# A hybrid encoder on one core: state-space tables built ahead in the front stage, y and the next operands loaded early

## The chip, the cores and the metric

The kernel runs on one core of a Trainium2 chip. The metric is the device time of one execution, in microseconds (us), as the median of several runs. A core has five engines that run their own instruction streams and meet at semaphores: TensorE (PE), which multiplies matrices and transposes; VectorE (DVE); ScalarE (ACT); GpSimd (POOL); and SyncE (SP), which here issues most DMAs. ScalarE issues DMAs too. SBUF is the working memory, PSUM takes TensorE's results, DRAM holds inputs, outputs and what doesn't fit.

## The reference

A trunk of two layers over 1040 tokens (16 learned ones and 1024 of input) of width 1024. Layer 0 projects the normalised tokens once and feeds two groups: attention with 8 heads, and a state-space layer with 64 groups of 16 channels, each with 64 complex states, run forwards and backwards:

```
bu = einsum('blgp,gnp->blgn', u, b_bar)            # inputs to the states
states = associative_scan(a_bar, bu)               # forwards, and reversed
y = u * d_skip + sum_dir einsum('blgn,gpn->blgp', states, c).real
y = gelu(y); y = y * sigmoid(y @ w_glu + b_glu)    # the gated linear part
h = concat([attention * silu(gate_a), y * silu(gate_b)]) @ w_out
```

Layer 1 is a chunkwise matrix memory (mLSTM) between two projections. Both layers end in a normalisation and a residual sum. All is in float32; TensorE's products are made of three products of a high and a low part (names with `_hi` and `_lo`).

## The kernel before

`trunk` runs the stages one after the other; each is a `nc.Block` in which every engine has its own program, and the next begins when all engines have come through. Within a program an engine keeps its written order, and a `wait_ge` holds everything behind it on that engine.

- `front` normalises the tokens, turns them so that features lie on partitions, and makes 36 projection units of 128 columns in the order u0..u7, k0 v0 k1 v1, then q, a, b for each of the 8 heads (a and b are the two SiLU gates). A unit is 72 matmuls (L1059): 8 tiles, 3 products, 3 pieces of columns. SP loads weights (L1038), GpSimd splits them (L1048, L1050) into one of three buffers, ScalarE takes u, k, v and q out of PSUM, VectorE normalises q and k (L1570 to L1579) and multiplies the gates (L1587). TensorE's step for a unit waits until the unit two before it has been read from the bank. VectorE also makes the state-space parameters here: `B`, `C`, and the powers `pw_in`, `pw_out` of the transition for 8 positions. ScalarE stores each u unit with one DMA (L1319).
- `s5_states` builds, for each batch of 8 groups, a table from `pw_in` and `B` with `complex_table` (six VectorE operations, L702 to L708), turns it on TensorE and multiplies it with u. A block of 8 positions is taken as one step, so 130 steps remain. Its SP loads u with 8 DMAs a batch (L738).
- `heads` runs attention on TensorE, ScalarE and VectorE while GpSimd runs the scan over the 130 steps (`s5_scan`).
- `s5_outputs` makes y, again in 8 batches of 8 groups. For a batch n: VectorE copies B into two halves (L896, L897) and builds the output table from `pw_out` and `C`, in two halves of six operations (L702 to L710). `lags(n)` on TensorE multiplies it with B (L937, L940), which gives the response over lags; VectorE copies that into `kt` (L914 to L918); SP spreads it with 8 small DMAs into `toe` (L873, "windows"). ScalarE and GpSimd gather the states from `Z` into `rhs` (L988, L976), SP loads u (L864). `mix(n)` on TensorE then adds three products for each group (L957, L959), ScalarE takes them out with GELU (L1000) and stores them to DRAM with 8 DMAs (L1004). TensorE's order is lags(0), lags(1), then lags(n+2), mix(n) for each n. Four PSUM banks take the outputs. The stage ends when the stores have landed.
- `s5_glu` loads the y tiles (L1931) and w_glu, splits y into a high part (ScalarE, L1964) and a low part (VectorE, L1986), weights on GpSimd (L280, L281), multiplies (L293), applies the sigmoid (L1971) and the gate (L1993, L1997), and stores into `cat`.
- `project_rows` multiplies `cat` with w_out: SP loads weight tiles (L382) and x (L376), ScalarE makes the high parts (L530, L521), VectorE and GpSimd the low parts (L601, L445), TensorE multiplies (L454). Weight tile 2 is loaded when GpSimd has finished with tile 0.

The rest (`conv_gates`, `mlstm_z`, `ogate`, a second `project_rows`) is layer 1.

Of the kernel before, what the change touches and what calls it, by code (L numbers as in the profile page):

```python
# [18 lines left out]
D = 1024  # L19
L = 1040  # L20
# [82 lines left out]
def trunk(nc, a, out):  # L103
    outer = ExitStack()
    Stage.finished = []
    with outer:
# [3 lines left out]
        def dram(name, *shape, dtype=F32):  # L110
            return nc.dram_tensor(f"{name}_d", shape, dtype).ap()
        d = dict(
            res=dram("res", L, D), part=dram("part", NT, P, D), u=dram("u", G, GP, T, CH), y=dram("y", G, GP, T, CH),
# [6 lines left out]
        constants(nc, top, a, c)  # L120
        with ExitStack() as even:
            se = Stage(nc, even)
            t = s5_tensors(se)
            kr = se.sb("k_hi", [P, KV, L], F32R), se.sb("k_lo", [P, KV, L], F32R)
# [5 lines left out]
            t["Z"] = se.sb("Z", [P, CH + 1, 2, G])  # L130
            s5_states(nc, c, d, t)
            heads(nc, c, d, kr, vt, t)
            s5_outputs(nc, c, d, t, vt)
        s5_glu(nc, a, c, d)
        with ExitStack() as with_h:
            sh = Stage(nc, with_h)
            h = [sh.sb(n, [P, KC, L], F32R) for n in ("h_hi", "h_lo")]
            project_rows(nc, a, d, c, a["w_out_even"], d["cat"], 0, ROWS, h=h)
            units, count = odd_units()
            weights = UnitWeights(nc, sh, [2 if kind in "qk" else KC for kind, _, _ in units] + [KC] * (4 * KC - 2))  # L140
            hs, sz0 = sh.sb("hs", [P, NT, MV]), sh.sb("sz0", [P, 2, L])
# [4 lines left out]
            ogate(nc, a, c, d, h, weights, len(units), sz0)  # L146
        project_rows(nc, a, d, c, a["w_out_odd"], d["hh"], 1, LAST_ROWS, out=out)

# [159 lines left out]
for _m in (112, 112, 128, 112, 112, 128, 112, 112, 112):  # L308
    ROWS.append((sum(n for _, n in ROWS), _m))
LAST_ROWS = [(META + i * P, P) for i in range((L - META) // P)]  # L310
# [12 lines left out]
def project_rows(nc, a, d, c, w_out, cat, layer, tiles, out=None, h=None):  # L323
# [9 lines left out]
    with stage(nc) as s:  # L333
        x = h if more else [s.sb(n, [P, HK, L], F32R) for n in ("x_hi", "x_lo")]
        w = [s.sb(n, [P, HK, D], F32R) for n in ("w_hi", "w_lo")]
        wr = s.sb("w_raw", [P, 2, D])
        xr = s.sb("x_raw", [P, HK, W])
# [7 lines left out]
        wl = [s.sem(f"w_loaded{b}") for b in range(2)]  # L345
        wh_done, wl_done, w_used = s.sem("w_hi_done"), s.sem("w_lo_done"), s.sem("w_used")
        xl = [s.sem(f"x_loaded{b}") for b in range(NQ)]
# [20 lines left out]
        with nc.Block() as block:  # L368
            @block.sync
            def _(sp):  # L370
# [275 lines left out]
def s5_tensors(s):  # L646


    t = {}
    t["B"] = s.sb("B", [P, 2, G, GP])  # L650
    t["C"] = s.sb("C", [P, 3, G, GP])
    t["pw_in"] = s.sb("pw_in", [P, T, 2, G])
    t["pw_out"] = s.sb("pw_out", [P, T, 2, G])
    t["step"] = s.sb("step", [P, 4, G])
    t["skip"] = s.sb("skip", [P, G])
    return t
# [36 lines left out]
def complex_table(nc, do, out, tmp, pw, x, sign, groups=GB):  # L693

    v, tt = nc.vector, nc.vector.tensor_tensor
# [9 lines left out]
    do.free(tt(tmp[:, 0], p(0), y(1), ALU.mult))  # L705
    do(tt(tmp[:, 1], p(1), y(0), ALU.mult))
    if sign > 0:
        return tt(out[:, 1], tmp[:, 0], tmp[:, 1], ALU.add)  # L708
    flat = [z.rearrange("p g s q -> p (g s q)") for z in (out[:, 1], tmp[:, 0], tmp[:, 1])]
    return v.scalar_tensor_tensor(flat[0], flat[1], -1.0, flat[2], ALU.mult, ALU.subtract)  # L710


def s5_states(nc, c, d, t):

    with stage(nc) as s:
# [13 lines left out]
        uv = d["u"].rearrange("g p s c -> s p g c")  # L729
        with nc.Block() as block:  # L730
            @block.sync
            def _(sp):
                for n in range(G // GB):
                    if n >= 2:
                        sp.wait_ge(loaded[n % 2], 16 * T * (n // 2))
                    g = slice(n * GB, (n + 1) * GB)
                    for j in range(T):
                        sp.dma_start(us[j * GP:(j + 1) * GP, g, :], uv[j][:, g, :]).then_inc(loaded[n % 2], 16)  # L738

            @block.vector  # L740
            def _(dve):
                do = Steps(dve, steps)
                do.free(nc.vector.memset(t["Z"][:, 0, :, :], 0.0))
                with do.loop(G // GB // 2, 12) as i:
                    for b in range(2):
# [4 lines left out]
                        do(complex_table(nc, do, table[:, b], tmp,  # L750
# [5 lines left out]
            def _(pe):  # L756
# [3 lines left out]
                for nb in range(G // GB):  # L760
# [11 lines left out]
                    pe.wait_ge(loaded[b], 16 * T * (nb // 2 + 1))  # L772
# [52 lines left out]
def s5_outputs(nc, c, d, t, vt):  # L825
# [6 lines left out]
    with stage(nc) as s:  # L832
# [5 lines left out]
        tmp = t["pw_in"][:, :, :, :].rearrange("p e q g -> p (e q g)").rearrange(  # L838
            "p (n h s f) -> p n h s f", n=2, h=GB // 2, s=T)
        kt = s.sb("kt", [GP, GB, K])  # L840
# [7 lines left out]
        built = s.sem("table_built")  # L848
# [4 lines left out]
        y_stored = [s.sem(f"outputs_stored{b}") for b in range(2)]  # L853
        steps = s.sem("dve_steps")
        uv = d["u"].rearrange("g p s c -> s p g c")
        yv = d["y"].rearrange("g p s c -> s p g c")
        with nc.Block() as block:
            @block.sync
            def _(sp):
                def load_u(n):  # L860
                    if n >= 2:
                        sp.wait_ge(done, (n - 1) * GB)
                    for j in range(T):
                        sp.dma_start(us[j * GP:(j + 1) * GP, n % 2, :, :],  # L864
                                     uv[j][:, n * GB:(n + 1) * GB, :]).then_inc(u_loaded[n % 2], 16)

                def windows(n):
# [3 lines left out]
                    for j in range(T):  # L871
                        off = (T - 1 - j) * GP
                        sp.dma_start(toe[j * GP:(j + 1) * GP, n % 2, :, :],  # L873
                                     kt[:, :, off:off + P]).then_inc(windowed[n % 2], 16)
                load_u(0)
                load_u(1)
                windows(0)
                windows(1)
                for n in range(2, NB):
                    load_u(n)  # L880
                    windows(n)
# [2231 lines left out]
```

## Time and profile before

| | |
|---|---|
| runs of the kernel before | 2755.52, 2761.51, 2766.86 us; median 2761.51 |
| the profiled execution, its own time | 2767.62 us |
| its span, first to last instruction | 2765.8 us, 40593 instructions |
| busy | PE 2509.6 (91%), DVE 1379.3 (50%), ACT 1015.8 (37%), POOL 1104.6 (40%) |
| DMA | 328.30 MB in 272199 packets, mean 119 GB/s |
| mean granted clock of TensorE | 0.959 |

The rows further down are from that one execution. Times count from the first instruction. PE is TensorE's matmuls, PEld its weight loads, SPq and ACTq are DMA issues on those engines. A row of the timeline gives start, duration, engine, line, operation, the tiles (written <- read), shape and count, and in brackets the idle time before it and who ended it. A merged row of several instructions spans from the first start to the last end.

### The profile page before, as it was taken

How to read it: one execution, taken by the hardware profiler on the slowest of the kernel's cores; microseconds unless marked ns; L12 is line 12 of the kernel's file. 1: busy time of each engine (PE TensorE's matmuls, PEld its weight loads, DVE VectorE, ACT ScalarE, POOL GpSimd, SP SyncE). 2: the span in 40 equal slices, each digit the busy share in tenths (PEclk: the TensorE clock that was granted, in tenths of full speed). 3: DMA queues.
4: the chain of work that ended last, by engine and by line, in shares of the span. 5: the costliest groups of instructions: out<-in, count | busy, mean ns of one | idle time of the engine just before them, and what ended most of it. 6: DMA issues, size and time to landing. Idle time of an engine off the chain costs nothing. (4 is left out here: it accounts for less than half of the span.)

```text
span 2765.8 us, 40593 instructions
## 1 busy us (share of the span) xinstructions
PE 2509.6 (91%) x15206; PEld 2169.5 (78%) x15206; DVE 1379.3 (50%) x2092; ACT 1015.8 (37%) x2146; POOL 1104.6 (40%) x1114
## 2 busy tenths in 40 slices
PE   6999998789996859799799999899998899999798
PEld 5988887678885658677588888777777689999687
DVE  6554334767776925414554453555555542222314
ACT  4232221766674332223223223356556420000331
POOL 3444441077674224402153553443343255554320
PEclk9999999989998879999899999999999899999899
DMA  6323332401101563445423343452533265442544
GB/s 165 109 69 108 106 101 77 66 25 48 47 31 39 102 158 118 141 156 159 118 89 127 116 155 119 135 178 93 172 126 131 84 231 174 141 140 93 184 167 152
DMA packets 272199, 328.30 MB, mean 119 GB/s; under 512 B 46068, under 2 KB 220814, under 8 KB 270870
## 3 DMA queue, kind: packets, MB, share of 16 engines
q1 hardware_dynamic: 236150, 247.62, 29.9%
q10 hardware_dynamic: 35872, 78.26, 7.6%
q8 instruction: 118, 1.93, 0.3%
q14 instruction: 59, 0.48, 0.1%
HBM read 212.75 MB, written 103.55 MB: 114 GB/s over the span
## 5 line engine op out<-in xcount | busy, mean ns | idle before, releaser
L1048 POOL TENSOR_TENSOR w_hi<-w_raw,ones 128x512 fp32r<-128x512 f32 (+1 forms) x232 | 282.1, 1216 | 775.6 <-PE r L1059 341.2
L1059 PE MATMUL r<-h_lo,w_hi 128*128 128x264 f32 (+1 forms) x1200 | 395.5, 330 | 7.4 <-PEq L2437 7.4
L1059 PE MATMUL r<-h_hi,w_lo 128*128 128x264 f32 (+1 forms) x1200 | 386.8, 322 | 0.0
L1059 PE MATMUL r<-h_hi,w_hi 128*128 128x264 f32 (+1 forms) x1200 | 386.2, 322 | 0.0
L1050 POOL TENSOR_TENSOR w_lo<-w_raw,w_hi 128x512 fp32r<-128x512 f32 (+1 forms) x232 | 343.3, 1480 | 18.2
L1059 PEld LDWEIGHTS r<-h_lo,w_hi 128*128 128x128 f32 x1200 | 226.9, 189 | 28.9 <-issue 9.9
L1059 PEld LDWEIGHTS r<-h_hi,w_hi 128*128 128x128 f32 x1200 | 227.0, 189 | 21.3 <-issue 2.4
L1059 PEld LDWEIGHTS r<-h_hi,w_lo 128*128 128x128 f32 x1200 | 226.8, 189 | 17.6
L445 POOL TENSOR_TENSOR w_lo<-w_raw,w_hi 128x512 fp32r<-128x512 f32 x64 | 86.9, 1384 | 212.2 <-ACT w_hi L521 212.0
L1749 PE MATMUL o<-v,prob 116*116 116x129 f32 (+1 forms) x1296 | 166.1, 274 | 0.3 <-ACT prob L1799 0.3
L1059 PE MATMUL x<-h_lo,w_hi 128*128 128x264 f32 (+1 forms) x432 | 156.1, 361 | 6.9 <-POOL w_lo L1050 6.9
L1749 PEld LDWEIGHTS o<-v,prob 116*116 116x116 f32 (+1 forms) x1296 | 158.3, 180 | 3.9 <-ACT prob L1799 0.5
L815 POOL TENSOR_TENSOR scan<-Z,step 128x256 f32<-128x256 f32 x130 | 96.4, 742 | 153.1 <-POOLq L186 109.0
L1059 PE MATMUL z<-h_lo,w_hi 128*128 128x264 f32 (+1 forms) x384 | 147.2, 383 | 6.8 <-PEq L186 4.7
L1059 PE MATMUL x<-h_hi,w_lo 128*128 128x264 f32 (+1 forms) x432 | 140.1, 324 | 0.0
L1059 PE MATMUL x<-h_hi,w_hi 128*128 128x264 f32 (+1 forms) x432 | 139.9, 324 | 0.0
L3042 DVE TENSOR_TENSOR buffer<-buffer 128x1040 f32<-128x1040 f32 x16 | 25.6, 1603 | 217.0 <-ACT buffer L3016 217.0
L1059 PE MATMUL z<-h_hi,w_hi 128*128 128x264 f32 (+1 forms) x384 | 128.0, 333 | 0.0
L1059 PE MATMUL z<-h_hi,w_lo 128*128 128x264 f32 (+1 forms) x384 | 127.7, 333 | 0.0
L1059 PE MATMUL r<-xc_hi,w_lo 128*128 128x264 f32 (+1 forms) x384 | 123.3, 321 | 0.0
L1059 PE MATMUL r<-xc_lo,w_hi 128*128 128x264 f32 (+1 forms) x384 | 123.2, 321 | 0.0
L1059 PE MATMUL r<-xc_hi,w_hi 128*128 128x264 f32 (+1 forms) x384 | 123.1, 321 | 0.0
(372 smaller groups left out, 6236.2 us busy)
## 6 DMA issues: line engine op xcount, KB each, us to landing
w_raw<-in_w_in_even SPq DMA_DIRECT2D x72, 256.0 KB, 2.9
w_raw<-in_w_in_odd SPq DMA_DIRECT2D x64, 256.0 KB, 3.4
w_raw<-in_w_ogate SPq DMA_DIRECT2D x64, 256.0 KB, 2.8
v_d<-vs ACTq DMA_DIRECT2D x8, 1152.0 KB, 4.2
us<-u_d SPq DMA_DIRECT2D x128, 65.0 KB, 3.2
xc_d<-xc ACTq DMA_DIRECT2D x8, 1040.0 KB, 6.5
qk_d<-qk ACTq DMA_DIRECT2D x16, 520.0 KB, 2.7
sz_d<-sz SPq DMA_DIRECT2D x8, 1040.0 KB, 6.8
```

The source lines that it names most:

```text
L445: nc.gpsimd.tensor_tensor(w[1][:, at % HK, cols], wr[:, at % 2, cols], w[0][:, at % HK, cols].bitcast(F32), ALU.subtract).then_inc(wl_done, 1)
L815: do(tt(tmp[:, :, :, :], now.broadcast_to([P, 2, 2, G]), t["step"][:, :, :].rearrange("p (o q) g -> p o q g", o=2), ALU.mult))
L1048: self.nc.gpsimd.tensor_tensor(hi, raw, one, ALU.mult).then_inc(self.hi_done, 1)
L1050: self.nc.gpsimd.tensor_tensor(lo, raw, hi.bitcast(F32), ALU.subtract).then_inc(self.split, 1)
L1059: ins = self.nc.tensor.matmul(bank[:, 0:n], w[:, u % self.buffers, k, :], z[:, off:off + n], start=(first and k == 0 and w is self.hi and ...
L1749: last = nc.tensor.matmul(o_slot(w)[0:m, :], sb[0:kn, n % NB, k, i * m:(i + 1) * m], vt[0:kn, k, g, :], start=(k == 0), stop=(k == NT - 1))
L3042: do(v.tensor_tensor(og[:, b, :], og[:, b, :], cz[:, b, :], ALU.mult))
```

## The change

Tables. The output tables are no longer built in `s5_outputs`. `front` builds them after gate products, 16 half tables of 4 groups (`build`), into a small buffer, and SP stores them to DRAM (`tab`, 8 MB). `s5_outputs` loads a whole table (1 MB) per batch. `complex_table` ends in a tensor_tensor for both signs and takes -C from the third plane of `C`.

u. It is stored as [T, GP, G, CH], with 8 DMAs a unit in place of one, and read back with one DMA a batch in place of 8, in both state-space stages.

Outputs. B is set apart for batches 0 and 1 first, and GpSimd's gathers wait for that. `kt` has two buffers. TensorE runs lags(0) to lags(3) ahead of mix(0). ScalarE issues half of the first windows, and of the last batch's stores SP issues the odd four. The stage no longer waits for its stores.

y. While the outputs run, SP loads finished y tiles 0 to 3 back into the memory of the keys and 4 and 5 into that of `C`; `s5_glu` loads only 6 and 7.

The next operands. A `room` below all stages of layer 0 holds B, the powers and so on, and later the first weight and x tiles of `project_rows`, which `s5_glu`'s SP loads at the end of its program. `hs` and `sz0` of layer 1 lie in it as well.

```diff
@@ trunk
-            res=..., u=dram("u", G, GP, T, CH), y=dram("y", G, GP, T, CH),
+            res=..., u=dram("u", T, GP, G, CH), y=dram("y", G, GP, T, CH),
+            tab=dram("tab", G // GB, P, 2, 2, GB // 2 * T * GP),
+        room = low.sb("room", [P, 2 * D + KC * FIRST_COLS])
+        given = dict(w=room[:, 0:2 * D]..., x=room[:, 2 * D:]..., w_loaded=..., x_loaded=..., y_loaded=..., y_stored=...)
+            given["y"] = [keys[:, j // 2, j % 2, :] for j in range(4)]
+            given["y"] += [spare[:, j * L:(j + 1) * L] for j in range(2)]
...
@@ project_rows, SP
-                load_w(0)
-                load_x(0, 0, 0)
-                load_w(1)
-                for q in range(1, NQ):
-                    load_x(0, 0, q)
+                if not given:
+                    load_w(0)
...
@@ complex_table
-    do.free(tt(tmp[:, 0], p(0), y(1), ALU.mult))
+    do.free(tt(tmp[:, 0], p(0), y(1 if sign > 0 else 2), ALU.mult))
     do(tt(tmp[:, 1], p(1), y(0), ALU.mult))
...
+    return tt(out[:, 1], tmp[:, 0], tmp[:, 1], ALU.add if sign > 0 else ALU.subtract)
@@ s5_states, SP
-                    for j in range(T):
-                        sp.dma_start(us[j * GP:(j + 1) * GP, g, :], uv[j][:, g, :]).then_inc(loaded[n % 2], 16)
+                    sp.dma_start(us[:, g, :], uv[:, g, :]).then_inc(loaded[n % 2], 16)
@@ s5_outputs, SP
+                def load_table(n):
+                    if n >= 4:
+                        sp.wait_ge(done, (n - 3) * GB)
+                    sp.dma_start(table[:, n % 4]..., d["tab"][n]...).then_inc(tab_loaded[n % 4], 16)
+                for n in range(2):
+                    load_table(n)
+                    load_u(n)
+                load_table(2)
+                load_table(3)
+                windows(0, range(0, T, 2))
                 windows(1)
+                def load_y(n):
+                    sp.wait_ge(y_stored[n % 2], 16 * T * (n // 2 + 1))
+                    if n >= 4:
+                        sp.wait_ge(lag, 2 * NB)
+                    sp.dma_start(given["y"][n], ydone[n]).then_inc(given["y_loaded"][n], 16)
                 for n in range(2, NB):
-                    load_u(n)
                     windows(n)
+                    load_u(n)
+                    if n + 2 < NB:
+                        load_table(n + 2)
+                    if n >= 3:
+                        load_y(n - 3)
+                load_y(NB - 3)
+                sp.wait_ge(y_copied, NB * GB)
+                for j in range(1, T, 2):
+                    sp.dma_start(yv[j][:, G - GB:G, :], ys[...]).then_inc(y_stored[(NB - 1) % 2], 16)
@@ s5_outputs, VectorE
-                tables(0)
+                do(v.memset(apart[:, :, :, :, :], 0.0))
+                set_b_apart(0)
+                set_b_apart(1)
                 for n in range(1, NB):
-                    tables(n)
+                    if n >= 2:
+                        set_b_apart(n)
                     lags(n - 1)
@@ s5_outputs, TensorE
-                            pe.wait_ge(built, 2 * n + h + 1)
+                            pe.wait_ge(set_apart, n + 1)
+                            pe.wait_ge(tab_loaded[n % 4], 16 * (n // 4 + 1))
-                lags(0)
-                lags(1)
+                for n in range(4):
+                    lags(n)
@@ s5_outputs, GpSimd and ScalarE
+                gp.wait_ge(set_apart, 2)
-                    for j in range(T):
+                    for j in range(0, T, 2 if n == NB - 1 else 1):
                         act.dma_start(yv[j][:, n * GB:(n + 1) * GB, :], ...).then_inc(y_stored[b], 16)
                 gather(1)
+                act.wait_ge(lag_copied, 2)
+                for j in range(1, T, 2):
+                    act.dma_start(toe[j * GP:(j + 1) * GP, 0, :, :], kt[0:GP, :, off:off + P]).then_inc(windowed[0], 16)
-                for b in range(2):
-                    act.wait_ge(y_stored[b], 16 * T * (NB // 2))
@@ front
+    for n in range(NX):
+        made_after[gates[max(n - 1, 0)]].append(n)
+                def store_tables(u):
+                    for n in made_after[u]:
+                        sp.wait_ge(tabled, n + 1)
+                        sp.dma_start(d["tab"][n // 2, :, :, n % 2, :], tabs[n % 2]...).then_inc(tab_stored[n % 2], 16)
+                    if u - 5 in gate_at:
+                        store_tables(u - 5)
-                            act.dma_start(uv[u], st[:, b, :, :]).then_inc(u_stored[b], 16)
+                            for g in range(GB):
+                                act.dma_start(uv[u * GB + g], st[g * GP:(g + 1) * GP, b, :, :]).then_inc(u_stored[b], 16)
+                def build(n):
+                    if n >= 2:
+                        dve.wait_ge(tab_stored[n % 2], 16 * (n // 2))
+                    do(complex_table(nc.vector, do, tabs[n % 2]..., ttmp, t["pw_out"]..., t["C"][:, :, half, :], -1, HG))
+                    dve.sem_inc(tabled, 1)
                     if kind in "ab":
                         gate(u)
+                        for one in made_after[u]:
+                            build(one)
@@ s5_glu, SP
-                for j in range(KC):
-                    sp.dma_start(yin[:, j, :, :], yv[j]).then_inc(yl[j], 16)
+                for j in range(KC - 2, KC):
+                    sp.wait_ge(given["y_stored"][j % 2], 16 * T * (KC // 2))
+                    sp.dma_start(late[:, j % 2, :], yv[j]).then_inc(yl[j], 16)
...
+                for b in range(2):
+                    sp.dma_start(given["w"][:, b, :], w_out[b]).then_inc(given["w_loaded"][b], 16)
+                for q in range(4):
+                    sp.dma_start(given["x"][:, k, :], cat[:, k, 0:FIRST_COLS]).then_inc(given["x_loaded"][q], 16)
```

## Rows read from the trace of the kernel before

**Rows 1.** Busy time in stretches: us, then PE, PEld, DVE, ACT, POOL (x instructions), clock, DMA.
```profile
20.50:476.40 455.90, 445.10 (x2750) 397.77 (x2748) 230.28 (x262) 134.24 (x233) 183.39 (x141) 1.00 0.35 101
476.40:548.20 71.80, 51.46 (x640) 45.15 (x640) 57.53 (x49) 48.59 (x96) 0.00 (x0) 0.88 0.49 61
...
870.20:917.00 46.80, 24.03 (x193) 16.45 (x193) 44.15 (x67) 8.80 (x5) 8.64 (x4) 0.69 0.25 45
917.00:1019.10 102.10, 82.34 (x705) 70.85 (x704) 60.46 (x96) 39.36 (x76) 24.71 (x12) 0.90 0.53 106
1019.10:1050.00 30.90, 14.82 (x73) 11.57 (x73) 20.11 (x9) 16.27 (x8) 10.79 (x8) 0.73 0.62 223
```

**Rows 2.** Waits from 870 to 1019: us in total, times, longest.
```profile
PE lag_zero L937 <- DVEq L905: 15.5, 1, 15.5
```

**Rows 3.** Groups by line and shape from 870 to 1019: busy us, mean ns.
```profile
L704 DVE TENSOR_TENSOR tab<-pw_in 128x512 f32<-128x512 f32 x16 | 11.1, 692 | 0.6
```

**Rows 4.** Timeline of TensorE: first lags at the lower clock, later lags, outputs.
```profile
882.91 0.29 PE L937 MATMUL lag_zero<-C,B 128*16 128x16 f32 x4 [15.53 <-DVEq L905]
...
884.15 0.29 PE L937 MATMUL lag_zero<-C,B 128*16 128x16 f32 x4
...
922.56 0.27 PE L937 MATMUL lag_zero<-C,B 128*16 128x16 f32 x4
...
928.66 0.49 PE L957 MATMUL yp<-us,toe 128*128 128x130 f32 x2
...
933.68 0.61 PE L959 MATMUL yp<-rhs,tab 128*128 128x130 f32 x4
```

**Rows 5.** DMA issues: times, KB each, median us to landing.
```profile
qk<-qk_d SPq DMA_DIRECT2D x8, 1040.0 KB, 5.0
...
v__316<-v_d SPq DMA_DIRECT2D x4, 1152.0 KB, 10.7
```

**Rows 6.** Timeline of ScalarE in the outputs stage: evictions, stores, gathers.
```profile
917.97 0.28 ACT L1000 ACTIVATE v<-yp 128x130 f32<-128x130 f32 x1 [38.93 <-PE yp L959]
...
958.47 0.74 ACT L1000 ACTIVATE v<-yp 128x130 f32<-128x130 f32 x4
...
962.07 3.81 ACTq L1004 DMA_DIRECT2D y_d<-v  x8
965.92 3.90 ACT L988 ACTIVATE rhs<-Z 64x1040 f32<-64x1040 f32 x2 [3.88 <-issue]
...
1007.96 0.79 ACT L1000 ACTIVATE v<-yp 128x130 f32<-128x130 f32 x4 [5.34 <-issue]
...
1013.24 3.70 ACTq L1004 DMA_DIRECT2D y_d<-v  x8
```

**Rows 7.** Timeline of SP: the windows of one batch.
```profile
953.49 5.56 SPq L873 DMA_DIRECT2D toe<-kt  x8
```

**Rows 8.** The gated linear stage's start: SP, VectorE, TensorE, GpSimd; line L1986 (min/median/max).
```profile
1019.14 2.05 SPq L264 DMA_DIRECT2D w_raw<-in_w_glu  x4
...
1029.88 2.33 DVE L1986 TENSOR_TENSOR y_lo<-y_in,y_hi 128x1040 fp32r<-128x1040 f32 x1 [37.80 <-ACT y_hi L1964]
...
1032.37 1.21 PE L293 MATMUL r<-y_lo,w_hi 128*128 128x264 f32 x3 [19.48 <-DVE y_lo L1986]
...
1030.39 2.97 POOL L281 TENSOR_TENSOR w_lo<-w_raw,w_hi 128x512 fp32r<-128x512 f32 x1
...
L1986 DVE TENSOR_TENSOR y_lo<-y_in,y_hi x8: 2172/2298/3217, 1029.9 to 1046.2; 128x1040 fp32r<-128x1040 f32 x8
```

**Rows 9.** The output projection's start: SP, ScalarE, TensorE.
```profile
1136.77 0.34 SPq L382 DMA_DIRECT2D w_raw<-in_w_out_even  x1
...
1141.93 0.50 ACT L530 ACTIVATE h_hi<-x_raw 128x352 fp32r<-128x352 f32 x1 [10.70 <-DMA x_raw<-cat_d]
...
1143.52 2.87 PE L454 MATMUL slot<-w_hi,h_hi 128*112 128x512 f32 x6 [13.55 <-ACT w_hi L521]
```

**Rows 10.** Timeline of VectorE in the front: a normalisation after a head's gates.
```profile
410.50 1.74 DVE L1570 TENSOR_TENSOR work<-work,scratch 128x1040 f32<-128x1040 f32 x1 [11.09 <-ACT work L1327]
```

More of the change, by code:

```diff
@@ L120, in trunk @@
         constants(nc, top, a, c)
+        below = outer.enter_context(ExitStack())
+        low = Stage(nc, below)
+        room = low.sb("room", [P, 2 * D + KC * FIRST_COLS])
+        given = dict(w=room[:, 0:2 * D].rearrange("p (b n) -> p b n", b=2),
+                     x=room[:, 2 * D:].rearrange("p (k m) -> p k m", k=KC),
+                     w_loaded=[low.sem(f"w_loaded{b}") for b in range(2)],
+                     x_loaded=[low.sem(f"x_loaded{b}") for b in range(4)],
+                     y_loaded=[low.sem(f"y_loaded{j}") for j in range(KC)],
+                     y_stored=[low.sem(f"outputs_stored{b}") for b in range(2)])
         with ExitStack() as even:
             se = Stage(nc, even)
-            t = s5_tensors(se)
-            kr = se.sb("k_hi", [P, KV, L], F32R), se.sb("k_lo", [P, KV, L], F32R)
+            t = s5_tensors(se, room)
+            keys = se.sb("keys", [P, 2, KV, L])
+            kr = keys[:, 0, :, :].bitcast(F32R), keys[:, 1, :, :].bitcast(F32R)
+            given["y"] = [keys[:, j // 2, j % 2, :] for j in range(4)]
+            spare = t["C"][:, :, :, :].rearrange("p q g n -> p (q g n)")
+            given["y"] += [spare[:, j * L:(j + 1) * L] for j in range(2)]
             vt = se.sb("v", [P, NT, KV, HD + 1])
@@ L129, in trunk @@
                 front(nc, a, c, d, h, t, kr, vt)
[L130 to L134, printed above, removed]
+            with ExitStack() as with_z:
+                t["Z"] = Stage(nc, with_z).sb("Z", [P, CH + 1, 2, G])
+                s5_states(nc, c, d, t)
+                heads(nc, c, d, kr, vt, t)
+                s5_outputs(nc, c, d, t, vt, given)
+            s5_glu(nc, a, c, d, given)
         with ExitStack() as with_h:
@@ L146, in trunk @@
             ogate(nc, a, c, d, h, weights, len(units), sz0)
+        below.close()
         project_rows(nc, a, d, c, a["w_out_odd"], d["hh"], 1, LAST_ROWS, out=out)
@@ L320, in load_rows, with project_rows @@
     return 16
-def project_rows(nc, a, d, c, w_out, cat, layer, tiles, out=None, h=None):
+def project_rows(nc, a, d, c, w_out, cat, layer, tiles, out=None, h=None, given=None):
     HK, SL, HQ = KC, 3, 2
@@ L643, in _, with s5_tensors @@
                         lower(t - 1)
-def s5_tensors(s):
+def s5_tensors(s, room):
     t = {}
-    t["B"] = s.sb("B", [P, 2, G, GP])
+    t["B"] = room[:, 0:2 * G * GP].rearrange("p (q g n) -> p q g n", q=2, g=G)
+    at = 2 * G * GP
+    for name in ("pw_in", "pw_out"):
+        t[name] = room[:, at:at + 2 * T * G].rearrange("p (e q g) -> p e q g", e=T, q=2)
+        at += 2 * T * G
+    t["step"] = room[:, at:at + 4 * G].rearrange("p (n g) -> p n g", n=4)
+    t["skip"] = room[:, at + 4 * G:at + 5 * G]
+    t["left"] = room[:, at + 5 * G:]
     t["C"] = s.sb("C", [P, 3, G, GP])
[L652 to L655, printed above, removed]
     return t
@@ L690, in load_matrices, with complex_table @@
                           a["ssm_c_" + part][r].rearrange("(k g) q n -> (g q) k n", k=KC)).then_inc(given["c_loaded"], 16)
-def complex_table(nc, do, out, tmp, pw, x, sign, groups=GB):
-    v, tt = nc.vector, nc.vector.tensor_tensor
+def complex_table(eng, do, out, tmp, pw, x, sign, groups=GB):
+    v, tt = eng, eng.tensor_tensor
     def p(q):
@@ L887, in _, with set_b_apart @@
                 f, r = slice(0, NS), slice(NS, P)
-                do.free(v.memset(apart[:, :, :, :, :], 0.0))
-                do(v.tensor_tensor(diag[:, :, :], t["skip"][0:GP, :].unsqueeze(2).broadcast_to([GP, G, GP]),
-                                   c["ident"][0:GP, 0:GP].unsqueeze(1).broadcast_to([GP, G, GP]), ALU.mult))
-                def tables(n):
+                def set_b_apart(n):
                     g = slice(n * GB, (n + 1) * GB)
@@ L1099, in front @@
     ready = (3, 7, 9)
+    HG = GB // 2
+    NX = 2 * G // GB
+    made_after = {u: [] for u in gates}
+    for n in range(NX):
+        made_after[gates[max(n - 1, 0)]].append(n)
     def made_at(u, p):
```

141 lines of the change are left out of this document (79 added, 62 removed).

## The prediction

> **What bounds the kernel now.** First the busy time by stretches, cut where the first DMA or instruction of each stage starts [rows 1]. The front (20.5 to 476.4) is TensorE's: 445.1 of 455.9 us busy at full clock. The states stage (476.4 to 548.2) is paced by VectorE, 57.5 of 71.8 us. The outputs stage splits in two: up to 917.0, when TensorE starts the first output, VectorE is busy 44.2 of 46.8 us; after that nothing is full (TensorE 82.3 of 102.1, granted clock 0.90). The gated linear stage opens with 30.9 us in which TensorE has 14.8. Then the waits: TensorE idles 15.5 us for the first table at the start of the outputs stage [rows 2]. One half table is six VectorE operations of 0.69 us [rows 3], so 16 halves are 66 us. These are the stretches that the change touches; stages from the second half of the output projection on see only code of the same shape.
>
> **Outputs: the start.** S is 870.2. Before, tables(0) and tables(1) stand ahead of the first lags on VectorE, and the first output matmul comes at S+46.8 [rows 4]. After, a table is a 1 MB load. The nearest loads land in 5.0 us and, two behind each other, in 10.7 [rows 5]; I take 5.0, because the first table is the first DMA of its stage with nothing ahead. The other new gate, the two copies of B, follows one memset and is done sooner, as GpSimd's gathers now wait for it. In lags(0) the first groups come 1.24 us apart at the lower clock, later ones 0.76 ((928.66-922.56)/8) [rows 4]; with five slow ones, as now, it takes 8.5. Lags 0 to 3 now run in one go: 8.5 + 3 x 6.1 = 26.8. VectorE's copies of a half fit into the half that follows, and each next table has 6 us. First output at S+32 instead of S+46.8: **14.8 us** (9 if the table takes 10.7; 20 if it were there at once).
>
> **Outputs: the cycle.** Before, seven cycles from the first eviction (917.97) to the last (1007.96) take 90.0 us, 12.9 each [rows 6]. Without the tables, 8.3 us a batch, VectorE drops out. ScalarE remains: 3.6 of evictions, 3.8 for eight store issues, 3.9 for two gathers, 11.35 from 958.47 to 969.82 [rows 6]; none of these is removed. TensorE needs 6.1 of lags and 5.6 of outputs [rows 4], 11.7. SP's chain is as long: window issues 5.6 [rows 7], 0.9 for the loads of u and the table, 5.0 until it lands, 11.5, and each starts with an end of outputs. Three chains of 11.35 to 11.7 that hand over to each other: I take 12.0 for the middle four cycles. Around them: cycle 0 is paced by TensorE, 5.3 + 3.8 + 3.9 = 13.0. In cycle 1 TensorE has filled its four banks and gone idle while ScalarE stores, so it resumes at the lower clock; such an eviction of eight took 1007.96 to 1013.24, 5.3 [rows 6], again 13.0. Cycle 6 has the same stall and no gather, 9.1. Sum 13.0 + 13.0 + 48.0 + 9.1 = 83.1, **6.9 us** less (9.5 at 11.35; nothing at the old 12.9).
>
> **Outputs: the end.** From the last store's issue to the next stage's first DMA 5.9 us pass (1013.24 to 1019.14) [rows 6, 8]: 3.7 of issue, then landing. Four issues on each of two engines are 1.85, nobody waits for the landing, about 1 for the barrier: **3.0 us** (2 to 4). SP waits for the last eviction and has only these four behind it.
>
> **Gated linear stage.** y for k = 0 to 5 now lies in SBUF; y 6 and 7 are asked for behind four weight loads, 2.1 us of issue, and are needed 12 us in (6 of ScalarE's splits, 16.27/8 each [rows 1]). ScalarE can begin as the stage starts. But see what VectorE and GpSimd do there. GpSimd's last operation, issued at 1030.39, ends at 1033.36, 2.97 us, and only 1.15 of it lies after VectorE's subtraction (1029.88 to 1032.21); the next subtraction then takes 3.2 where the shortest took 2.17 [rows 8]. They ran one after the other; the first subtraction, 2.33, shows the least of it. Before, GpSimd had seven of its eight splits behind it when y arrived; after, all eight fall among the eight subtractions. Together they need 18 + 9 us either way, and that begins some 3 us into the stage either way, before with the first weights, after with ScalarE's first split. So TensorE's first unit, which needs the last subtraction, ends about 30 us into the stage as before (30.9): **1 us**, between 0 and the 9 that ScalarE's earlier start would allow. The Trainium skill (SBUF — State Buffer, "Who interferes with whom") says that a VectorE operation with two SBUF inputs and a GpSimd operation that reads SBUF exclude each other for whole instructions. By that rule the gain here is the 1 us; by the first subtraction's row alone it would be up to 9.
>
> **Output projection.** The first two weight tiles and x tiles are loaded while the stage before still computes. Stage start 1136.77, ScalarE's first split 1141.93, TensorE's first matmul 1143.52 after 13.55 idle [rows 9]. ScalarE now starts at the barrier: 5.2 less, and the chain behind it (split, GpSimd's low part, the load of weight 2 that waits for that) moves along: **5 us** (3 to 5.2). The six DMAs, 2.4 MB, go out after SP's last gate load, two units before the stage ends; SP has nothing behind them.
>
> **Costs taken at nothing.** Front: 16 builds, 66 us, on a VectorE that is busy 230 of 456 us [rows 1]. A build follows a gate product; the next normalisation comes 11.09 us after the last product [rows 10], a build is 4.2, or 9 if GpSimd's four splits alternate with it. Behind a build waits the other gate's product, which TensorE needs one unit (11.6 us) later. If that cover goes, each build shows in full: 67 us. The builds are bounded below by 0, as TensorE leaves no gap to win. Table stores stand in SP's queue behind weight loads two units ahead of their use. Eight u stores for one cost ScalarE 3.8 instead of 0.5 a unit [rows 6]; it is busy 134 of 456 us, and TensorE asks for the bank a unit later; uncovered, 8 x 3.3 = 27. States: eight loads for 64, SP's issue only; VectorE sets the pace there, so 0 (at most 1). The y reloads run on SP behind windows and tables, 0.4 us each; late, they would cost the next cycle that much.
>
> **Sum.** 14.8 + 6.9 + 3.0 + 1 + 5 = 30.7. The profiled execution took 2767.6 (span 2765.8), so 2736.9; it lies 6.1 above the median of the three runs, 2761.5, so a median of about **2731**.
>
> **Rivals.**
> 1. Exclusion doesn't bind in the gated linear stage (or GpSimd's splits go first in a bunch): 8 more, 2723. For: the first y_lo took only 2.33 [rows 8]. Against: the 2.97 and 3.2 behind it.
> 2. The cycle doesn't shorten: table, window and store traffic share the DMA engines, busy 0.53 already [rows 1], with 16 MB of tables added in stores and loads, and each table gates lags. The gain is 14.8 + 3 + 1 + 5 = 24, or 18 if the first table takes 10.7: 2738 to 2744.
> 3. Slower: the builds surface in the front. Place: the gate products of a head. It decides from the point where a build holds VectorE past TensorE's next need of that bank, over 7 us late. Price 67 - 31 = 36: 2798. For: VectorE's waits are then shared with GpSimd. Against: the 11 us gaps and two banks.
> 4. The change doesn't do what it says: TensorE, with more idle at the banks, runs lags and outputs mostly at the lower clock (granted 0.69 in the first stretch now [rows 1]), and becomes the bound: 1.24/0.76 times 6.1 + 5.6 is 19 a batch, 158 with the load ahead for the stage's 149 now; 9 lost there, 6 gained behind it, 2764.
>
> **How the numbers follow.** Forecast 0.55 (2724 to 2738), rival 1 0.15, rival 2 0.20, rival 3 0.04, rival 4 0.06. All gains at their best (20, 9.5, 4, 9, 5.2) give 47.7, 2714; all at their worst (9, 0, 2, 0, 3) 14, 2747; the runs of before lie 5 around their median. Range 2716 to 2746. A measurement tells 0.5%, 13.8 us: faster (under 2747.7) 0.90, same 0.06 (rival 4 and the end of rival 2), slower 0.04.
>
> **What would show it.** Right: first output matmul 32 us into the stage; VectorE idle in it; ScalarE's evict, store, gather back to back in the middle cycles at 11.4 to 12; the next stage's first DMA 25 us earlier; y_lo operations of about 3.3 alternating with splits; TensorE's first matmul of the projection 2 us after the stage starts; TensorE without gaps in the front. Wrong: TensorE waiting for table loads in each cycle, y_lo at 2.2 throughout, or waits of TensorE on gate products before 476.

## The result, and the profile after

The changed kernel takes 2747.19 us (median of five runs, 2745.50 to 2751.28) against a median of 2761.51: ratio 0.9957, 95% interval 0.9940 to 0.9973, so 0.4% faster. One of the five runs of the kernel before took 3652.64 us, far off the other four (2755.52 to 2766.86), and the ratio leaves it out. The forecast was 2731, in a range from 2716 to 2746. A second series beside other kernels gave 2746.18 and the same ratio, 0.9957 (0.9939 to 0.9974). The sign was right, but the gain is 14.3 us between the medians and about 12 by the ratio, near the 13.8 that the prediction called measurable, where the sum had 30.7. The profiled execution took 2746.78 us, span 2745.0, mean granted clock 0.967 (0.959 before).

The stretches of [rows 1], cut at the same events, in the changed kernel (us, then PE, PEld, DVE, ACT, POOL busy, granted clock, DMA share, GB/s):

```profile
20.50:476.80 456.30, 444.08 (x2750) 396.73 (x2748) 326.57 (x358) 133.78 (x233) 197.83 (x141) 1.00 0.42 120
476.80:548.00 71.20, 51.82 (x640) 45.50 (x640) 57.53 (x49) 48.86 (x96) 0.00 (x0) 0.88 0.20 61
868.90:901.50 32.60, 27.64 (x264) 19.66 (x265) 15.57 (x36) 8.84 (x5) 8.61 (x4) 0.84 0.65 195
901.50:1006.80 105.30, 74.40 (x635) 65.22 (x633) 13.11 (x32) 37.80 (x76) 23.17 (x12) 0.92 0.69 169
1006.80:1041.40 34.60, 18.07 (x83) 16.04 (x84) 20.16 (x9) 17.05 (x9) 26.23 (x10) 0.66 0.36 117
```

Read it against [rows 1]. The front is as long as before although VectorE carries 96 more us in it. The outputs stage needs 32.6 us to its first eviction; before, the first came 47.8 us into the stage (870.2 to 917.97). But from there to the stage's end it is 105.3 us where it was 101.2, with VectorE all but idle (13.1 busy) and nobody else full. And the gated linear stage's opening has grown: GpSimd is busy 26.2 us with ten instructions, where eight took 10.8.

By events the account closes. First eviction 15.2 earlier relative to the stage, seven batches 7.6 longer (97.6 against 90.0), end of the stage 3.6 shorter, gated linear stage 2.2 longer (113.1 against 111.0), entry into the projection 5.1 shorter: 14.0, and 1.3 were won ahead of the outputs stage. So the projection's first matmul comes at 1128.24 instead of 1143.52, 15.3 earlier. Another 1.3 lie in the rest of that layer, up to SP's first load of the next (1356.01 against 1372.61). The profiled spans differ by 20.8; the remaining 4.2 arise in the second layer, where the change only moves two buffers. Nothing here explains them; the profiled run of before lay 6.1 above its median.

One batch in the middle of the changed outputs stage, ScalarE and then SP (timeline):

```profile
932.68 0.74 ACT L1036 ACTIVATE v<-yp 128x130 f32<-128x130 f32 x4
...
936.29 6.67 ACTq L1040 DMA_DIRECT2D y_d<-v  x8
943.00 3.89 ACT L1024 ACTIVATE rhs<-Z 64x1040 f32<-64x1040 f32 x2 [6.75 <-issue]
...
946.79 0.75 ACT L1036 ACTIVATE v<-yp 128x130 f32<-128x130 f32 x4
...
936.02 6.83 SPq L888 DMA_DIRECT2D toe<-kt  x8
```

ScalarE waits for nothing but TensorE's next output, some tenths of a microsecond each: evictions 3.6, store issues 6.67, copies 3.9, 14.1 in all. That is the back-to-back chain that the prediction described, with one link grown: the same eight store issues took 3.81 in [rows 6]. SP's row says what changed beside them. Its eight windows start at 936.02, with the stores; in the kernel before SP first issued eight u loads there, and its windows came when the stores were out. The windows too have grown, 6.83 against the 5.56 of [rows 7].

The start of the gated linear stage (GpSimd, VectorE, then TensorE; the brackets are idle time before, and who ended it):

```profile
1010.88 1.16 POOL L297 TENSOR_TENSOR w_hi<-w_raw,ones 128x512 fp32r<-128x512 f32 x1 [28.25 <-DMA w_raw<-in_w_glu]
1012.11 2.96 POOL L298 TENSOR_TENSOR w_lo<-w_raw,w_hi 128x512 fp32r<-128x512 f32 x1
1015.03 15.06 POOL L297 TENSOR_TENSOR w_hi<-w_raw,ones 128x512 fp32r<-128x512 f32 x1
...
1009.09 9.97 DVE L2068 TENSOR_TENSOR y_lo<-keys,y_hi 128x1040 fp32r<-128x1040 f32 x4 [35.89 <-ACT y_hi L2046]
1018.95 4.50 DVE L2068 TENSOR_TENSOR y_lo<-C,y_hi 128x1040 fp32r<-128x1040 f32 x2
1023.31 4.00 DVE L2068 TENSOR_TENSOR y_lo<-y_in,y_hi 128x1040 fp32r<-128x1040 f32 x2
1027.18 2.06 DVE L2075 TENSOR_TENSOR out<-gate,keys 128x1040 f32<-128x1040 f32 x1
...
1015.13 1.23 PE L310 MATMUL r<-y_lo,w_hi 128*128 128x264 f32 x3 [11.03 <-POOL w_lo L298]
1031.48 1.24 PE L310 MATMUL r<-y_lo,w_hi 128*128 128x264 f32 x3 [8.20 <-POOL w_lo L298]
```

GpSimd's third split takes 15.06 us instead of about 1.1 and ends at 1030.1, one microsecond after VectorE has finished its last difference and its first product. TensorE is idle for 11.0 us (8.4 of them within the stage, which starts at 1006.77) and 8.2 us until GpSimd's low parts come; in [rows 8] it waited for VectorE's y_lo.

### The profile page after: what moved, and what is told of

It is laid out like the page before. It is cut to its first block and busy times, and to the rows that moved or that the text cites. A ratio compares the mean times of both kernels' runs of the same rounds, so it can differ in the third digit from the quotient of the medians.

```text
span 2745.0 us, 40557 instructions
## 1 busy us (share of the span) xinstructions
PE 2496.6 (91%) x15206; PEld 2160.5 (79%) x15206; DVE 1397.3 (51%) x2092; ACT 1012.8 (37%) x2146; POOL 1130.7 (41%) x1114
## 5 line engine op out<-in xcount | busy, mean ns | idle before, releaser
L1085 POOL TENSOR_TENSOR w_hi<-w_raw,ones 128x512 fp32r<-128x512 f32 (+1 forms) x232 | 289.6, 1248 | 759.7 <-PE r L1096 326.4
L1087 POOL TENSOR_TENSOR w_lo<-w_raw,w_hi 128x512 fp32r<-128x512 f32 (+1 forms) x232 | 350.3, 1510 | 18.2
L833 POOL TENSOR_TENSOR scan<-Z,room 128x256 f32<-128x256 f32 x130 | 96.4, 741 | 152.7 <-POOLq L749 108.6
L3098 ACT ACTIVATE buffer<-r,cols_a 128x264 f32<-128x264 f32 (+1 forms) x42 | 23.1, 550 | 269.8 <-PE r L1096 265.3
```

What stands on the lines that cost most here:

```text
L833: do(tt(tmp[:, :, :, :], now.broadcast_to([P, 2, 2, G]), t["step"][:, :, :].rearrange("p (o q) g -> p o q g", o=2), ALU.mult))
L1085: self.nc.gpsimd.tensor_tensor(hi, raw, one, ALU.mult).then_inc(self.hi_done, 1)
L1087: self.nc.gpsimd.tensor_tensor(lo, raw, hi.bitcast(F32), ALU.subtract).then_inc(self.split, 1)
L3098: nc.scalar.activation(og[:, o % 2, off:off + m], src, ACT.Sigmoid, bias=c["col"]("b_ogate", o)).then_inc(read, 1)
```

## The experiments

Theory: SP's window copies, now in flight beside ScalarE's stores, make the store issues longer, and this is the whole loss in the batches; and in the gated linear stage VectorE's differences keep GpSimd from the splits. Rivals: the other new traffic (tables, wide u loads, y reloads) slows the issues; the differences themselves set the pace. In what follows "seven batches" is the time from the first eviction of batch 0 to that of batch 7.

**e1_hold_windows.** In SP's loop, with a semaphore that ScalarE raises behind its eight stores:

```
 def windows(n, ...):
     sp.wait_ge(lag_copied, 2 * n + 2)
+    if n >= 2: sp.wait_ge(issued, n - 1)
...
-    windows(n)
     load_u(n); load_table(n + 2); load_y(n - 3)
+    windows(n)
```

> SyncE issues the eight window copies of a batch only after ScalarE has issued the eight y stores of the batch two before; u, table and y loads go ahead of them. Theory (window copies issued at the same moment slow the store issues): eight store issues fall from 6.6 back to about 3.8 us, a batch takes 11.3 to 11.8 us instead of 13.95, seven batches 80 to 83 us instead of 97.6, the time about 2731 (16 less than 2747). Rival 1 (the table, u and y traffic of the same moment slows them): the issues stay at 6.4 to 7 us and the time at 2745 to 2750. Rival 2 (the held windows come too late): the issues fall to 3.8, but TensorE then waits for windows and a batch stays at 13 us or more.

Measured: 2733.87 us (four runs, 2731.39 to 2736.56), ratio to the kernel before 0.9900 (0.9871 to 0.9928); 13 us less than the changed kernel. SP and ScalarE around one batch's stores:

```profile
945.11 0.33 SPq L881 DMA_DIRECT2D us<-u_d  x1
945.48 0.43 SPq L897 DMA_DIRECT2D tab<-tab_d  x1
945.95 0.43 SPq L911 DMA_DIRECT2D keys<-y_d  x1
949.54 5.92 SPq L891 DMA_DIRECT2D toe<-kt  x8
...
945.42 4.01 ACTq L1043 DMA_DIRECT2D y_d<-v  x8
949.56 3.90 ACT L1027 ACTIVATE rhs<-Z 64x1040 f32<-64x1040 f32 x2 [4.17 <-issue]
```

The eight issues take 4.01 beside a u load, a 1 MB table and a y reload that start with them: the rival's traffic is all there, and the issues are nearly as short as before the change (4.0 to 4.2 in five of the seven batches, 5.4 and 4.9 in batches 1 and 6). The middle batches take 11.5 to 11.7. Seven batches come to 86.4, not 80 to 83: batches 0, 1 and 6 kept 13.1, 15.6 and 11.2. In batches 1 and 6 TensorE idles 6.05 and 5.17 us ahead of the second half, until ScalarE has emptied a bank, and then runs at the lower clock. The first row is such a stretch, granted clock 0.53; the second lies in a middle batch, 1.00 (columns as in [rows 1], then GB/s):

```profile
914.00:921.00 7.00, 6.14 (x32) 5.85 (x32) 0.00 (x0) 2.41 (x9) 0.51 (x1) 0.53 0.48 68
...
942.00:946.00 4.00, 4.00 (x41) 3.62 (x39) 0.00 (x0) 1.64 (x7) 0.86 (x1) 1.00 0.79 152
```

**e2_no_tables.**

```
-    if n + 2 < NB:
-        load_table(n + 2)
...
-    pe.wait_ge(tab_loaded[n % 4], 16 * (n // 4 + 1))
+    pe.wait_ge(tab_loaded[n % 4], 16)
```

> The four table loads of batches 4 to 7 (1024 KB each) are left out, so that those batches compute with the tables of batches 0 to 3; all else stays, the windows at the stores' moment too. Theory: the eight store issues stay at 6.4 to 7 us, a batch at 13.5 to 14, since the windows are still there. Rival (general DMA traffic): the issues of batches 2 to 5, beside which the tables were issued, fall to about 4 us and a batch to about 11.5.

Measured: 2753.38 us in a single run. ScalarE and SP in a batch with no table in flight:

```profile
966.80 7.76 ACTq L1038 DMA_DIRECT2D y_d<-v  x8
...
966.53 6.81 SPq L888 DMA_DIRECT2D toe<-kt  x8
973.38 1.18 SPq L880 DMA_DIRECT2D us<-u_d  x1
974.61 0.45 SPq L908 DMA_DIRECT2D keys<-y_d  x1
```

Beside the windows the issues stay at 6.6 to 7.8, and seven batches take 104.2. The tables are not the cause.

**e8_half_windows.** From batch 2 on each window copy leaves out four of the eight groups, which are then computed with old windows:

```
+    few = GB if n < 2 else GB // 2
-    sp.dma_start(toe[rows, n % 2, :, :], kt[..., :, off:off + P])
+    sp.dma_start(toe[rows, n % 2, 0:few, :], kt[..., 0:few, off:off + P])
```

> The changed kernel, but the windows of batches 2 to 7 carry the first four of the eight groups only (the other four are computed with windows of an earlier batch): as many copies at the same moment, each half as large. Theory in its first form (what the copies move slows the store issues): eight store issues take 4.5 to 5.5 us instead of 6.6. Second form (their number, eight issues by SyncE at the same moment, slows them): still 6.3 to 7 us.

Measured: the six store issues of batches 0 to 5 take 4.98, 5.12, 5.58, 5.74, 4.97 and 4.85, mean 5.2: half of the way from 6.6 to 3.8. Seven batches take 88.9, the time of a single run is 2738.09. The number of copies is the same, so it is what they carry that counts; a copy has half as many bytes and half as many 512-byte rows, and the run does not tell these two apart. The fifth batch, ScalarE and SP:

```profile
959.53 4.97 ACTq L1041 DMA_DIRECT2D y_d<-v  x8
...
959.26 5.12 SPq L889 DMA_DIRECT2D toe<-kt  x8
```

Size does not decide alone, though. In the kernel before, the stores of [rows 6] went out beside eight u loads of the same size as the windows, and took 3.81. The issues of the outputs stage there (times, KB each, median us to landing):

```profile
us<-u_d SPq DMA_DIRECT2D x64, 65.0 KB, 2.9
...
toe<-kt SPq DMA_DIRECT2D x64, 64.0 KB, 2.6
```

The loads come from DRAM; the windows are read from SBUF, as the stores are, and written to SBUF. No run puts copies of one kind in place of the other, so what it is in the windows that counts stays open.

**e6_old_windows_first.** The kernel before, with one exchange:

```
 for n in range(2, NB):
+    windows(n)
     load_u(n)
-    windows(n)
```

> The kernel before with one pair of lines exchanged: SyncE issues the eight windows of a batch ahead of the eight u loads, as the changed kernel does. Theory: in each batch where the lags are copied by the time the stores begin, the windows now go out beside them, and eight store issues take 6 to 7 us instead of 3.8 (where VectorE's tables make the windows late by some us, 4.5 to 6); seven batches take 95 us or more instead of 90. Rival (the slow issues belong to something else that the change brought, such as the wide u loads or the y reloads): the issues stay at 3.7 to 4.0 us.

Measured: 2763.8 us in a single run (2757.70 for the kernel before, one run beside it). The store issues now depend, batch by batch, on where the windows fall (ScalarE, then SP):

```profile
933.86 6.09 ACTq L1004 DMA_DIRECT2D y_d<-v  x8
...
960.24 3.74 ACTq L1004 DMA_DIRECT2D y_d<-v  x8
...
935.23 5.94 SPq L873 DMA_DIRECT2D toe<-kt  x8
941.21 3.92 SPq L864 DMA_DIRECT2D us<-u_d  x8
...
962.63 5.58 SPq L873 DMA_DIRECT2D toe<-kt  x8
```

Where the windows start 1.4 us into the stores, these take 6.09; where they come 2.4 us behind the stores' start, 3.74. So the slow issues need nothing else of the change. Seven batches took 92.7, not the 95 expected, as only four of the eight store issues were hit hard (5.98, 6.09, 5.21, 6.69).

**e3_y_in_glu.** All eight y tiles are loaded in the gated linear stage:

```
-    if n >= 3:
-        load_y(n - 3)
-load_y(NB - 3)
...
-for j in range(KC - 2, KC):
-    sp.wait_ge(given["y_stored"][j % 2], 16 * T * (KC // 2))
+for j in range(KC):
+    sp.wait_ge(given["y_stored"][j % 2], 16 * T * (j // 2 + 1))
```

> The finished y tiles are loaded in the gated linear stage, all eight, instead of six of them during the outputs. Theory: in the outputs nothing changes (store issues 6.4 to 7 us, seven batches 97 to 98 us); in the gated linear stage GpSimd's first eight splits run before VectorE's differences as in the kernel before, none takes over 4 us, and the stage takes about 111 us instead of 113, so that the time is 2743 to 2747, not slower. Rival 1 (the reload's traffic slows the store issues): the seven batches fall below 92 us. Rival 2 (as forecast, the early tiles are worth something in the gated linear stage): the stage takes 114 us or more, the time is 2748 to 2752.

Measured: 2744.60 us (2743.12 to 2748.73), ratio 0.9943 (0.9925 to 0.9961), no slower than the changed kernel. Store issues beside windows 6.6 to 6.8, seven batches 98.6: the reload costs the outputs nothing. The gated linear stage takes 110.5 us, as before the change (111.0), where the changed kernel took 113.1 and, in `after_again`, 112.1. GpSimd was held up here too, 17.94 us, but by then it was at its eighth split, which the first unit doesn't need:

```profile
1021.35 17.94 POOL L298 TENSOR_TENSOR w_lo<-w_raw,w_hi 128x512 fp32r<-128x512 f32 x1
```

So the expectation that no split takes over 4 us was wrong, the one on the stage was right. Loading y during the outputs, one of the parts of the change, brings nothing by itself.

**e4_split_first.**

```
 for j in range(KC):
     dve.wait_ge(hid, j + 1)
+    if j == 1: dve.wait_ge(weights.split.sem, 6)
...
+    if i == 0 and b == 0: dve.wait_ge(weights.split.sem, 8)
     do(nc.vector.tensor_tensor(out[:, b, :] ..., ALU.mult))
```

> In the gated linear stage VectorE waits, after its first difference, until GpSimd has split the first weight unit, and ahead of its first product of gate and y until the second unit is split. Theory (VectorE's differences keep GpSimd's split waiting, and TensorE waits for the split): no split of the first unit takes over 4 us, TensorE's waits for w_lo of 11.0 and 8.2 us fall to under 4 each, the first sigmoid starts about 27 to 29 us after the stage's start instead of 34.7, the stage takes 106 to 108 us instead of 113, the time is about 2741. Rival (the differences themselves set the pace, TensorE then waits for y_lo as long): first sigmoid 33 us or more after the start, the time 2746 to 2750.

Measured: the stage takes 109.1 us instead of 113.1, the first sigmoid comes 30.6 after its start instead of 34.7; a gain of 4, not the 5 to 7 expected. The time, 2746.96 (2739.94 to 2747.43), doesn't resolve this alone; its profiled run spent 3 us more in the seven batches (100.5). GpSimd, then TensorE:

```profile
1018.86 1.04 POOL L297 TENSOR_TENSOR w_hi<-w_raw,ones 128x512 fp32r<-128x512 f32 x1
1019.97 2.98 POOL L298 TENSOR_TENSOR w_lo<-w_raw,w_hi 128x512 fp32r<-128x512 f32 x1
1022.91 2.90 POOL L297 TENSOR_TENSOR w_hi<-w_raw,ones 128x512 fp32r<-128x512 f32 x1
1025.90 3.06 POOL L298 TENSOR_TENSOR w_lo<-w_raw,w_hi 128x512 fp32r<-128x512 f32 x1
...
1016.59 1.23 PE L310 MATMUL r<-y_lo,w_hi 128*128 128x264 f32 x3 [9.35 <-POOL w_lo L298]
1021.85 1.24 PE L310 MATMUL r<-y_lo,w_hi 128*128 128x264 f32 x3 [2.29 <-DVE y_lo L2070]
```

TensorE's second wait for a split (8.2) is gone, the first (9.35) is the load of the weights and the first splits, and in between it now waits for y_lo, 5.0 in five pieces: for the part of the gain that did not come, the rival holds.

**after_again** and **e5_both** (e1 and e4 together).

> The changed kernel as it is, once more beside the others of this call. It should come to 2745 to 2751, ratio 0.994 to 0.997 to the kernel before; in its outputs stage the eight store issues of a batch should again take 6.4 to 7.1 us and seven batches 97 to 100 us, since every run with the windows at the stores' moment has shown that.

Measured: 2746.18 us (2744.27 to 2748.40); store issues 6.5 to 7.6, seven batches 101.8, a little more than expected, mostly because the evictions of batches 1, 4 and 6 took 3.5 longer together.

> Both edits together: windows held until the stores are issued, and the first weight units split ahead of VectorE's differences. Theory: the held windows were worth 13 us (2733.9 against 2747.2), the order of splits and differences 4.1 us by the trace (first y_hi to first sigmoid 30.4 us instead of 34.5), they lie in different stages and add up: about 2730 (2726 to 2733), ratio to the kernel before 0.986 to 0.990. Rival: the 4.1 us of the gated linear stage are given back later and the time stays at 2733 to 2736.

Measured: 2729.94 us (2726.93 to 2733.55), ratio 0.9903 (0.9886 to 0.9920). Seven batches 83.9, first sigmoid 29.1 after the stage's start, stage 107.6. In the trace both gains are there, each in its stage. The times do not show that they add up: 2729.94 is what was expected, but the ratio 0.9903 is no lower than the 0.9900 of e1, and the intervals overlap.

**e7_gather_dve.** As e5, and the copies for rows 0 to 63 move from ScalarE's loop to VectorE's:

```
-    nc.scalar.activation(rhs[rows, n % 2, :, q, :], t["Z"][...], ACT.Copy)
+    v.tensor_copy(rhs[rows, n % 2, :, q, :], t["Z"][...])
```

> As both edits together, and the copies of the states that ScalarE makes for each batch (3.8 to 3.9 us) are made by VectorE, which is idle for most of this stage. Theory (after the hold ScalarE's chain of evictions, stores and copies bounds the first and the last two batches, TensorE the middle ones at 11.6 us each): the middle batches stay at 11.4 to 11.8 us, batches 0, 1 and 6 lose 3 to 4 us each and TensorE waits less than 3 us ahead of them, the time is 2717 to 2723. Rival (VectorE's copies and GpSimd's copies of the same states hold each other up): copies of 4 us and more, no batch shorter than before, 2730 or more.

Measured: 2725.38 us (2722.55 to 2726.72), ratio 0.9883 (0.9867 to 0.9900), the fastest here, but short of 2717 to 2723. Seven batches take 74.2. Batches 0 and 1 became shorter, as expected (9.3 and 10.4 instead of 13.1 and 14.3 in e5), and so did batch 5, which was not (9.2 instead of 11.5); batch 6 hardly did (9.7 instead of 10.0). Batches 2 to 4 stay at 11.6 to 12.4, and the store issues of batches 1 to 4 are long again (5.7 to 7.3). ScalarE, then SP:

```profile
930.57 7.32 ACTq L1049 DMA_DIRECT2D y_d<-v  x8
...
925.57 7.16 SPq L891 DMA_DIRECT2D toe<-kt  x8
932.77 1.02 SPq L881 DMA_DIRECT2D us<-u_d  x1
933.83 1.02 SPq L897 DMA_DIRECT2D tab<-tab_d  x1
934.90 0.45 SPq L911 DMA_DIRECT2D keys<-y_d  x1
```

With ScalarE's chain shorter, the next batch's stores reach the tail of the held windows (issued until 932.7, landing a median of 3.8 us after their issue), and TensorE waits for windows, 5.4 us in three waits: of the second rival of e1 this wait has come true here. The rival named ahead is there in part: VectorE's copies take 1.06 in the median, but 2.83 at most, where GpSimd copies too; a pair comes to 3.8 at most, and three batches became shorter all the same.

**e10_undo_ends.** The last batch's eight stores go back to ScalarE alone, and the projection loads its own first tiles; what SP did for both in their place goes out:

```
-    for j in range(0, T, 2 if n == NB - 1 else 1):
+    for j in range(T):
...
-                if not given:
-                    load_w(0)
-                    load_x(0, 0, 0)
+                load_w(0)
+                load_x(0, 0, 0)
```

> The changed kernel with two parts undone: the last batch's stores are issued by ScalarE alone, and the output projection loads its first weight and x tiles itself, after its stage has started. By the prediction's steps, which the trace of the changed kernel bore out: last eviction's start to the next stage's first DMA 10.5 to 11.5 us instead of 7.6; last sigmoid to the projection's first matmul 13 to 14 us instead of 8.4; about 8 us more in all. Rival (the gains are hidden behind something else): under 1.5 and under 2 us.

Measured: 2755.33 us in a single run. Last eviction to the next stage's first DMA 9.41 instead of 7.58 (issue 3.70 instead of 1.89), less than the 10.5 expected; last sigmoid to the projection's first matmul 12.78 instead of 8.35, also just under the 13 to 14 expected. Both gains are real, 1.8 and 4.4. The time itself, 8 us above the changed kernel's, can't be put down to these two alone, as seven batches took 102.2 in this run instead of 97.6. The first is half of the end's 3.6; the other half, that no one waits for the landing any more, was not undone and so is argued, not shown.

## Why the prediction was wrong, step by step

**Outputs, the start: right.** 14.8 forecast, 15.2 measured. The first lag starts 4.9 us after the stage's first DMA (868.94), where 5.0 was forecast for the table, and the first output 26.7 us after that, where the four lags were priced at 26.8. The 7.71 us in the bracket begin before the stage does:

```profile
873.86 0.27 PE L972 MATMUL lag_zero<-C,room 128*16 128x16 f32 x4 [7.71 <-DMA tab<-tab_d]
```

**Outputs, the cycle: the step that failed.** The term "3.8 for eight store issues" was carried over from [rows 6] as if it belonged to the operation. It belonged to what SP did at that moment. The first batch after the change shows it with no table and no reload in flight (SP, then ScalarE):

```profile
906.32 6.77 SPq L888 DMA_DIRECT2D toe<-kt  x8
...
906.58 6.61 ACTq L1040 DMA_DIRECT2D y_d<-v  x8
```

Seven store issues come to 44.8 us in the changed kernel (29.2 before, 26.6 in the forecast); everything else in the seven batches to 52.8, where the forecast has 56.5. So the chain was right, ScalarE's evictions, issues and copies back to back, and one link was mis-sized by 18.2 us; less the 3.7 by which the rest stayed under its price, that turned 6.9 won into 7.6 lost. Of the 18.2, 2.6 were there before the change: 3.8 was near the shortest of the seven, not their mean, 4.2. The prediction did list SP's windows and ScalarE's stores side by side, as two chains of equal length, and didn't ask what the one does to the other. The diff says it: `windows(n)` moves ahead of `load_u(n)`, and both wait for the same end of outputs that releases the last eviction.

The Trainium skill (DMA: Bandwidth & Descriptors, "Issuing engines are not separate DMA queues") says that DMAs started by different engines run on the same 16 DMA engines and interleave, and that a second issuer saves only issue time. The runs fit that where transfers meet: eight stores beside eight windows take 6.7 us to issue, and half windows give back half; that the shared engines are the place is not shown. For the last batch, with nothing else in flight, four stores on each of two engines took 1.89 and 1.87, half of 3.70, so there the issue time was saved in full.

**Rival 2** (the cycle doesn't shorten, 2738 to 2744) came nearest, and for part of its reason: of the traffic it names, windows and stores, not tables (e2). It stopped at no gain, whereas the cycle became longer.

**Outputs, the end: right.** 3.0 forecast, 3.6 measured.

**Gated linear stage: wrong.** Forecast was 1 us won, measured are 2.2 lost (1.1 in `after_again`). It was right that VectorE and GpSimd exclude each other, and that y's early arrival only brings the two lists of operations onto each other. The step that failed is that splits and differences take turns, so that the first unit would end as before. They do take turns at times: 2.9 to 3.1 for a split in e4. But in the changed kernel one split stood for 15.06 us through some six VectorE operations, and the splits were what the first unit lacked. The loss is all ahead of the first sigmoid: 34.7 us after the stage's start instead of 32.5, and from there to the last 78.4 to 78.5 in both kernels. e3 and e4 show that order decides, since either way of letting the splits go first wins it back (110.5 and 109.1). In e5 too a split was held, for 13.50, but it belonged to the second unit. The Trainium skill (SBUF — State Buffer, "SBUF: two separate sides") says that of a VectorE operation with two SBUF inputs and a GpSimd operation that reads SBUF, the one that starts first gets the shared ports for its whole instruction and the other blocks. The traces agree that a split can wait for a whole difference: in e4 splits of 2.9 to 3.1 stand where 1.0 to 1.3 is the time alone. Why the wait lasts one operation in some places and six or seven in others, these runs do not settle.

**Output projection: right.** 5 forecast, 5.1 measured; undone, it costs 4.4. The stage's last sigmoid, ScalarE's first split and TensorE's first matmul, against [rows 9]:

```profile
1119.89 1.13 ACT L2053 ACTIVATE sigmoid<-r,cols_a 128x1040 f32<-128x1040 f32 x1 [8.92 <-PE r L310]
1126.65 0.50 ACT L549 ACTIVATE h_hi<-room 128x352 fp32r<-128x352 f32 x1 [5.64 <-PEq L203]
...
1128.24 2.87 PE L473 MATMUL slot<-w_hi,h_hi 128*112 128x512 f32 x6 [8.48 <-ACT w_hi L540]
```

**Costs taken at nothing: right.** VectorE carries 96 us more in the front, where 66 were priced, and all of it is hidden; the outputs stage even begins 1.3 earlier, which nothing here explains. Rivals 3 and 4 did not occur.

With the windows held and the splits first, e5 comes to what was forecast: seven batches 83.9 (83.1 forecast), time 2729.94 (2731). In part this is luck: batch 1 and batch 6 are longer there than priced (14.3 and 10.0 for 13.0 and 9.1), the middle ones shorter (46.5 for 48.0), and the gated linear stage gains 3.4 on the kernel before where the forecast had 1.

## What to carry to other kernels

In these traces the duration of a DMA issue was not a constant of the operation: before pricing a chain with it, look at what the other queue issues in the same microseconds, and whether the change moves something there. Where two lists of operations on VectorE and GpSimd exclude each other, price the worst order, and put the one that the next engine lacks in front by a wait. Data that arrive earlier can cost time if they release an engine that then blocks another.

## What was not expected of the hardware

Eight store issues by ScalarE took mostly 3.7 to 4.2 us (5.4 at most) beside loads by SP, a 1 MB table among them, 4.9 to 5.7 beside eight copies of 32 KB from SBUF to SBUF, and 6.5 to 7.8 beside eight of 64 KB; the copies' own issues grew from about 5.6 to 6.8. Where in the DMA path this arises is open. So is why the seventh batch's issues, with no window in flight, still took 4.6 to 5.4 in every run but e7 (5.21 before the change): in the changed kernel one of its eight stores took 1.50 where most took 0.45. One GpSimd operation of about 1.1 us was stretched to 15.06 and another of 1.3 to 17.94 while VectorE ran operations with two inputs in SBUF back to back.
